# Tile shapes and order of the small fp32 products in a hybrid encoder trunk: stationary blocks of 64 and 32 columns, and alternating row halves

**Trace summary.** How to read it: one execution, slowest core, us unless ns; L and a number is a source line. 1 busy time by engine, 2 the same in 40 slices (tenths; PEclk the granted TensorE clock), 3 DMA queues, 4 the chain that set the end, 5 groups by cost and what they waited for, 6 DMA issues and landing times.

```text
span 2847.9 us, 44052 instructions
## 1 busy us (share of the span) xinstructions
PE 2796.7 (98%) x15216; PEld 2274.7 (80%) x15216; DVE 1991.5 (70%) x2606; ACT 1596.1 (56%) x2274; POOL 316.1 (11%) x305
## 2 busy tenths in 40 slices
PE   8999999999999999999999999999999999999998
PEld 8998988888767777776899989888887777777766
DVE  4148884466488888888541579744855888888884
ACT  4324344343478888887432343442534888888874
POOL 1031000024001001010010300000431001000000
PEclk9999999999999999999999999999998999999999
DMA  6122222165599999999330222322746999999981
GB/s 195 37 56 66 66 78 79 58 189 201 192 342 386 386 386 386 385 381 346 112 93 26 70 64 65 85 77 67 211 163 220 357 385 386 387 386 385 383 306 52
DMA packets 309650, 604.93 MB, mean 212 GB/s; under 512 B 20076, under 2 KB 140940, under 8 KB 309392
## 3 DMA queue, kind: packets, MB, share of 16 engines
q1 hardware_dynamic: 297552, 564.01, 55.0%
q0 software_dynamic: 11968, 39.15, 5.4%
HBM read 546.45 MB, written 56.62 MB: 212 GB/s over the span
## 4 chain that ended last, share of the span: by engine, by line
PE 81%; issue 13%; DVE 4%; DVEq 1%; DMA 1%; ACT 0%; POOL 0%; POOLq 0%; SPq 0%; ACTq 0%
PE PS L1925 20%; PE PS L1927 20%; PE PS L1926 20%; PE PS L1954 13%; PE PS L1905 3%; PE PS L2146 1%; PE PS L2270 1%; PE PS L2160 1%; PE PS L2189 1%; PE PS L2203 1%; DVE rA L1445 1%; PE PS L2180 1%; DVE flo L1321 1%; DVE s L1435 1%; DMA xe<-h_rows,idxT 0%
## 5 line engine op out<-in xcount | busy, mean ns | idle before, releaser
L1316 DVE TENSOR_TENSOR wlo<-raw,whi 128x1024 fp32r<-128x1024 f32 (+2 forms) x872 | 1027.0, 1220 | 356.2 <-ACT whi L858 348.0
L858 ACT ACTIVATE whi<-raw 128x1024 fp32r<-128x1024 f32 (+2 forms) x872 | 889.3, 1046 | 313.7 <-PE PS L1927 303.3
L1954 PE MATMUL PS<-hT,fhi 128*128 128x512 f32 (+1 forms) x2048 | 453.0, 343 | 0.7
L1925 PE MATMUL PS<-whi,xeT 128*96 128x512 f32 x1024 | 406.9, 397 | 2.6 <-DVE xeT L1326 2.6
L1927 PE MATMUL PS<-whi,xeT 128*96 128x512 f32 x1024 | 405.1, 396 | 0.0
L1926 PE MATMUL PS<-wlo,xeT 128*96 128x512 f32 x1024 | 403.4, 394 | 0.0
L1925 PE MATMUL PS<-whi,hT 128*128 128x432 f32 (+1 forms) x960 | 361.0, 376 | 1.7 <-DVE hT L1326 1.4
L1926 PE MATMUL PS<-wlo,hT 128*128 128x432 f32 (+1 forms) x960 | 356.4, 371 | 0.0
L1927 PE MATMUL PS<-whi,hT 128*128 128x432 f32 (+1 forms) x960 | 356.4, 371 | 0.0
L1954 PEld LDWEIGHTS PS<-hT,fhi 128*128 128x128 f32 x2048 | 316.2, 189 | 44.8 <-issue 2.1
L1954 PE MATMUL PS<-hT,flo 128*128 128x512 f32 (+1 forms) x1024 | 264.1, 339 | 0.0
(11 more groups left out here) (289 smaller groups left out, 3631.8 us busy)
## 6 DMA issues: line engine op xcount, KB each, us to landing
raw<-in_w_gate_e SPq DMA_DIRECT2D x256, 512.0 KB, 8.9
raw<-in_w_up_e SPq DMA_DIRECT2D x256, 512.0 KB, 8.0
raw<-in_w_down_e SPq DMA_DIRECT2D x256, 512.0 KB, 8.9
raw<-in_w_in SPq DMA_DIRECT2D x64, 512.0 KB, 4.3
raw<-in_w_in SPq DMA_DIRECT2D x48, 432.0 KB, 4.5
gate_logits<-raw SPq DMA_DIRECT2D x32, 384.0 KB, 2.7
gate_logits<-fout SPq DMA_DIRECT2D x32, 384.0 KB, 2.7
gates<-gate_logits SPq DMA_DIRECT2D x32, 384.0 KB, 5.5
```

The source lines that it names most:

```text
L858: A(whi[slot % SPLIT][:, 0:w], raw[slot][:, 0:w], ACT.Copy).then_inc(s_hi, 1)
L1316: V.tensor_tensor(wlo[j % SPLIT][:, 0:w], raw[j % slots][:, 0:w], whi[j % SPLIT][:, 0:w].bitcast(F32), ALU.subtract).then_inc(s_lo, 1)
L1925: nc.tensor.matmul(out, x[0], w[0], start=first, stop=False)
L1954: m = nc.tensor.matmul(PS[:, bb, 0:(t1 - t0) * 128], w[wn], x[xn](t0, t1), start=first and p == 0, stop=last and p == 2)
```

**Old kernel.**

| what | value |
|---|---|
| time, median of 3 runs | 2843.73 us (2843.72 to 2848.23) |
| time of the profiled execution | 2849.69 us |
| its span | 2847.9 us |
| PE busy | 2796.7 us (98%), 15216 instructions |
| PEld busy | 2274.7 us (80%), 15216 instructions |
| DVE busy | 1991.5 us (70%) |
| ACT busy | 1596.1 us (56%) |
| granted TensorE clock, mean | 0.991 |
| chain of waits by engine | PE 81%, issue 13%, DVE 4%, DVEq 1%, DMA 1% |

**Task.**

```python
# A and C, for each head and each block of 128 queries
p = jax.nn.softmax(s, axis=-1).astype(v.dtype)
o = jnp.einsum('bkgqs,bskd->bqkgd', p, v)

# GLA, chunks of 64 tokens, 4 heads of 64, forwards and backwards
b_last = b[:, :, -1]                     # sum of log_a over a chunk
att = jnp.einsum('bcihd,bcjhd->bchij', q * jnp.exp(b - b_mid), k * jnp.exp(b_mid - b))
o_intra = jnp.einsum('bchij,bcjhe->bcihe', jnp.where(tri, att, 0.0), v)
o_inter = jnp.einsum('bcihd,bchde->bcihe', q * jnp.exp(b), prev)

# router, before the choice of tokens by each expert
aff = jax.nn.softmax((hf @ w_router).astype(F32), axis=-1)
```

**Change tried.** It touches five products, and leaves what they compute as it was.

- L2054, probability times value of A and C: the stationary block of 128 columns (the queries) becomes two of 64, which write partitions 0 to 63 and 64 to 127. Both blocks of one block of keys follow each other.
- L2108, the sums of a chunk: the stationary block of 128 columns becomes four of 32.
- L2160, the GLA's products of keys and queries: the two halves of 64 rows alternate, instead of four products of one half and then four of the other.
- L2180 and L2189, the GLA's output: the full products are cut into two stationary blocks of 64 columns and are all issued first; the products with the state follow them all, with the two row halves alternating. Before, both kinds alternated in four groups.
- L2270, the router: the stationary block of 128 columns becomes four of 32.

```diff
@@ -2051,9 +2051,10 @@
                             pe.wait_ge(s_o, l * 12 + m // 4 - 1)
                         v0 = (VA if kind == "A" else VC) + 64 * (h // 2)
                         for k in range(nk):
-                            mm = nc.tensor.matmul(PS[:, 4 + (m // 4) % 2, h * HD:(h + 1) * HD],
-                                                  PT[:, m % 2, k * 128:(k + 1) * 128], u[:, k0 + k, v0:v0 + HD],
-                                                  start=k == 0, stop=k == nk - 1)
+                            for r in (0, 64):
+                                mm = nc.tensor.matmul(PS[r:r + 64, 4 + (m // 4) % 2, h * HD:(h + 1) * HD],
+                                                      PT[:, m % 2, k * 128 + r:k * 128 + r + 64],
+                                                      u[:, k0 + k, v0:v0 + HD], start=k == 0, stop=k == nk - 1)
                         mm.then_inc(s_pv, 1)
                     if n in F_UNITS and F_UNITS.index(n) % 4 == 0:
                         gate_step(l, F_ATT + F_UNITS.index(n) // 4, 0, 2)
@@ -2105,8 +2106,10 @@
                         nc.tensor.matmul(PS[:, 1, :], zlT[:], w3[:], start=True, stop=True).then_inc(s_g[2], 1)
                     if n >= 1:
                         for k in range(4):
-                            mm = nc.tensor.matmul(PS[:, 0, 128 + 2 * k:130 + 2 * k], la[:, m, k * 128:(k + 1) * 128],
-                                                  cst[:, K_IND:K_IND + 2], start=True, stop=True)
+                            for r in range(0, 128, 32):
+                                mm = nc.tensor.matmul(PS[r:r + 32, 0, 128 + 2 * k:130 + 2 * k],
+                                                      la[:, m, k * 128 + r:k * 128 + r + 32],
+                                                      cst[:, K_IND:K_IND + 2], start=True, stop=True)
                         mm.then_inc(s_g[5], 1)
                     if n < NT:
                         gate_step(l, F_GLA + n, 1 if n else 3, 6)
@@ -2154,9 +2157,9 @@
                         pe.wait_ge(s_h[5], l * NT + n)
                         if n < NT:
                             pe.wait_ge(s_h[1], l * NT + n + 1)
-                        for par in range(2):
-                            g = slice(64 * par, 64 * par + 64)
-                            for k in range(4):
+                        for k in range(4):
+                            for par in range(2):
+                                g = slice(64 * par, 64 * par + 64)
                                 mm = nc.tensor.matmul(PS[:, par, k * 128:(k + 1) * 128],
                                                       TT[g, 1, k * 128:(k + 1) * 128], TT[g, 0, k * 128:(k + 1) * 128],
                                                       start=True, stop=True)
@@ -2172,20 +2175,23 @@
                         if n >= 2:
                             pe.wait_ge(s_h[9], l * NT + n - 1)
                         ga, gb = TILE_GROUP[m]
-                        for par in range(2):
-                            g = slice(64 * par, 64 * par + 64)
-                            for p in range(2):
-                                h = 2 * p + par
-                                ob = PS[:, (5, 2)[par], p * HD:(p + 1) * HD]
-                                mm = nc.tensor.matmul(ob, both[:, par, p * 128:(p + 1) * 128],
-                                                      u[:, m, VD + h * HD:VD + (h + 1) * HD],
-                                                      start=True, stop=False, skip_group_check=True)
-                                for d in range(2):
-                                    k = 2 * d + p
-                                    for c in range(2):
-                                        ch = 2 * m + c
-                                        if ch == (2 * ga if d == 0 else 2 * gb - 1):
-                                            continue
+                        for p in range(2):
+                            for c in range(2):
+                                for par in range(2):
+                                    h = 2 * p + par
+                                    nc.tensor.matmul(PS[64 * c:64 * c + 64, (5, 2)[par], p * HD:(p + 1) * HD],
+                                                     both[:, par, p * 128 + 64 * c:p * 128 + 64 * c + 64],
+                                                     u[:, m, VD + h * HD:VD + (h + 1) * HD],
+                                                     start=p == 0, stop=False, skip_group_check=True)
+                        for p in range(2):
+                            for d in range(2):
+                                k = 2 * d + p
+                                for c in range(2):
+                                    ch = 2 * m + c
+                                    if ch == (2 * ga if d == 0 else 2 * gb - 1):
+                                        continue
+                                    for par in range(2):
+                                        g = slice(64 * par, 64 * par + 64)
                                         mm = nc.tensor.matmul(
                                             PS[64 * c:64 * c + 64, (5, 2)[par], p * HD:(p + 1) * HD],
                                             TT[g, 2, k * 128 + 64 * c:k * 128 + 64 * c + 64],
@@ -2267,8 +2273,9 @@
 
                     pe.wait_ge(s_thi, l * TPL + (T_N1 + 2 * t + 2 + 2))
                     for k in range(KT):
-                        mm = nc.tensor.matmul(routed(t // 4)[:, t % 4, :], h2t[t % 4][:, k, :],
-                                              wr[:, k, :], start=k == 0, stop=k == KT - 1)
+                        for r in range(0, 128, 32):
+                            mm = nc.tensor.matmul(routed(t // 4)[r:r + 32, t % 4, :], h2t[t % 4][:, k, r:r + 32],
+                                                  wr[:, k, :], start=k == 0, stop=k == KT - 1)
                     mm.then_inc(s_rt, 1)
 
                 def norm1_t(t):
```

**Outcome.** The edit saved 1.3% of the run time.

| what | before | after |
|---|---|---|
| time, median | 2845.98 us (2843.72 to 2848.88, 4 runs) | 2808.82 us (2807.88 to 2809.86, 4 runs) |
| span of the profiled execution | 2847.9 us | 2808.1 us |
| PE busy, instructions | 2796.7 us, 15216 | 2753.6 us, 16720 |
| DVE busy | 1991.5 us | 1986.0 us |
| granted TensorE clock, mean | 0.991 | 0.993 |

The ratio of after to before is 0.9869, with a 95% interval of 0.9852 to 0.9886: 37 us less. In the later runs beside the experiments the kernel before gathers in two clusters, 2843 to 2846 us and 2847 to 2851 us, so a difference of two single profiled spans (39.8 us here) is uncertain by about 4 us, and the medians are to be used; even the median of the kernel before came out at 2845.1 us in one set of runs and at 2847.76 us in the other.

A forecast was written before the change was run, and what follows sets the result against it. PE was taken to bound every touched stage. GLA output -18.6 us, L2160 -7, chunk sums +3.4, router +1.6 and probability times value +6 gave -15 us, so 2829 us, range 2806 to 2852.

The forecast's parts named there:

- the saving in the GLA: GLA over 12 tiles: output from 2.96 to 1.4 us a tile, -18.6 us; alternating row halves at L2160, -7 us.
- chunk sums and router: Blocks of 32 columns: chunk sums 0.79 to 1.07 us, +3.4 us; router 1.69 to 1.82 us, +1.6 us.
- a visit of n narrow instructions: One stay of PE's queue in narrow-block products, priced at 0.32 us for its two shape switches plus 0.0235 us per instruction.
- That PE bounds the touched stages and savings reach the end: Attention and GLA: PE's records leave almost no gap, so what its queue saves or gains goes nearly whole to the end.
- the price of a visit: Probability times value, per unit: four key blocks 0.74 to 0.70 us, three 0.56 to 0.60, two 0.37 to 0.51.
- the sum over the visits: Probability times value, 96 units (32 of four key blocks, 16 of three, 48 of two): +6 us in all.
- The switch of about 0.16 us: Each change of tile shape between small and full instructions, read from the GLA's output groups, costs about 0.16 us.
- The strongest way to the other side: 64-column blocks over all 128 rows do not overlap and 96 attention visits pay switches in full, +31 us: 2859 us.

**Why the prediction missed: one price, taken from 64 columns, was used for 32.**

The kernel went from 2845.98 to 2808.82 us, 37 us less. Forecast were 15 us less, from 2843.73 to 2829 us, with a range of 2806 to 2852 us that holds the result. The direction and the saving in the GLA held. The forecast saving was less than half of the measured one, mainly by the price of blocks of 32 columns: 20 of the 22 us that are missing were lost there, and 6 more in probability times value; that single runs add up to more than the joint one is told below.

**The main cause of the miss: chunk sums and router, forecast +5 us, measured -15 us.** The step read: "a visit of n narrow instructions costs about 0.32 + 0.0235n us". The 23.5 ns came from products of 64x64 in which two column halves alternate, and it was used for blocks of 32 columns with four quarters alternating. These cost 10.5 ns (0.67 us for the router's 64, where 1.82 us were forecast and a block of 128 columns had taken 1.69 us). With the blocks of 32 columns in router and chunk sums alone the kernel took 2830.07 us against 2845.1. The shape alone does not do it: with the same 64 instructions in the router, but one quarter's eight products ahead of the next quarter's, a tile took 1.83 us (28.6 ns each) and the whole kernel 0.9997 of the time before. The alternation of the quarters is what makes the gain, 1.83 to 0.67 us. It is no full overlap: at 28.6 ns a quarter's 16 instructions would take 0.46 us. Whether quarters in turn are held by the array's columns or by the place in PSUM that neighbours in the queue then add to, no run parts. Of the 15 us some 2.4 are the granted clock (below), and not all that a tile saves reaches the end: 12 x (1.69 - 0.67) + 12 x (0.79 - 0.36) would be 17.4 us, but behind the router's product of the fifth tile PE now waits 1.4 us in one layer and 1.8 us in the other for VectorE, and the chunk sums' stretch becomes only 1.9 to 2.0 us shorter in each layer.

The Trainium skill, "TensorE: Matmul & The Clock Gate", section "LDWEIGHTS (loading the stationary operand)", has a weight load cost its number of columns divided by 1.2, in ns, whatever its rows. An estimate from that is 107 ns for 128 columns and 27 ns for 32. The measured 93 to 106 ns and, in turn, 28.6 ns lie near it. The same page, in "Part 3: Packing small matmuls — row/col tiling", says that a load overlaps with matmuls in flight only when its row group differs. The measurement here is otherwise: all quarters use all 128 rows, and 64 of these instructions still took 0.67 us in place of 1.83 us when only their columns differed from one to the next.

**That PE bounds the touched stages and savings reach the end: held in the main, not in the attention.** With the GLA's changes alone the kernel took 2818.24 us against 2845.1 (27 us less), with the blocks of 32 columns in router and chunk sums alone 2830.07 (15 us less), with the two blocks of 64 columns in probability times value alone 2845.36 (nothing). The three add up to 42 us, and the joint change gives 37. The clock accounts for most of the gap: the profiled kernel before was granted 1.2 GHz for 3.4 us at 600 us and again at 757 us, which costs it about 2.4 us. The kernels with only the GLA's changes and with only the blocks of 32 columns each escape both stretches and so count these 2.4 us twice, while the kernel with all changes escapes the first and has one like the second at 739 us, which leaves it about 1.1 us of the 2.4. Each kernel was profiled once, so how often this happens is open.

**The GLA: held.** The forecast took off 18.6 us for its output and 7 us for the alternating row halves, 25.6 in all. By the traces a tile's output falls from 2.78 to 1.28 us and its products of keys and queries from 1.64 to 1.09 us, of which the products in front of them take back 0.08; over 12 tiles that makes 23.6 us, and the run of it alone gained 27 us (23 to 32), with the clock's 2.4 us in it. One sum was off: the output was put at four times 0.74 = 2.96 us a tile, where the trace before has 2.78 us.

**Probability times value: the price of a visit held, the sum over the visits did not.** Forecast were +6 us, measured was nothing clear of noise, 0.3 us inside an interval of -1.7 to +4 us. The two ends were seen as priced: the units of four key blocks gained 0.05 us on average (forecast 0.04), those of two lost 0.13 us (forecast 0.14). But over a layer's attention the loss was 0.4 us where 3 were forecast. The losses were added up as if PE set the time everywhere. In the kernel before it does not: at four places of a layer the first product of a piece of the gate projection starts 0.14 to 0.15 us after ScalarE has emptied the bank of the piece before, so the time of that product is set by ScalarE, and a lag of PE is in part swallowed there. At these four places 0.8 us of the lag go, 0.4 us of it at one (before, ScalarE's copy ends at 383.84 us and the product starts at 383.99 us; with the narrow blocks 384.57 and 384.71 us). The places of the rest are not shown.

**The switch of about 0.16 us: held where it could be tested.** With the full products cut to 64 columns but left in four groups, a group of 12 instructions still took 0.65 us, and the kernel gained only 7 us (5 to 10), of which 2.8 are the change and about 2.4 the clock.

**The strongest way to the other side** (halves over all 128 rows do not overlap, 2859 us) did not come: with the halves of probability times value alternating the kernel took the time of before, and with all key blocks of one half ahead of the other half's it took 2855.07 us against 2847.76.

**What to carry to other kernels.**

When few moving columns make the weight load the limit, cut the stationary block into column parts and let neighbours in the queue take different parts; price each width and order from a row of its own, as the 23.5 ns of alternating halves did not carry over to alternating quarters, which took 10.5 ns. Each change between such products and wider or differently placed ones costs about 0.15 us, so gather them: in visits of eight instructions the gain was eaten, visits of 32 and 64 took less than half of the time before (0.36 of 0.79 us, 0.67 of 1.69 us). The same cut without the alternation gave nothing. And when parts of a change, run alone, add up to more than the whole, compare the granted clock of each trace stretch by stretch: here about 2.4 us of two of the three parts were the clock's.

**What the runs showed of the hardware.**

- A block of 32 columns costs 28.6 ns an instruction in turn and 10.5 ns with four quarters alternating. The gain is 2.7 times, not four.
- Instructions of a part that is not the busiest are nearly free. In the GLA's output after, a tile with 24 instructions for the products with the state takes as long as one with 32; in the first, one column half has 16 of them as in the full tile, and the other half 8. Timeline of PE after:

```profile
519.80 0.68 PE L2195 MATMUL PS<-kvs,TT 64*64 64x64 f32 x24
...
534.04 0.69 PE L2195 MATMUL PS<-kvs,TT 64*64 64x64 f32 x32
```

- Row halves of 64 overlap less: 16 instructions of 128 columns went from 1.64 to 1.09 us by order alone, a third, not half.
- The granted clock follows small shifts in time. The kernel before, with PE busy for 9.98 of the 10 us up to 600 us, ran at 1.2 GHz from 600.0 to 603.4 us, and two kernels less than 0.6 us away from it at that point did so too; five kernels that reached the same work 1.8 us or more earlier, or 4.5 us later, stayed at 2.4 GHz and took 1.3 to 1.6 us less for it. What decides it is open.
- It also differed between two kernels with the same router. At 2170 to 2185 us, in the choice of tokens, the kernel before had a mean of 0.66 (1.2 GHz up to about 2180 us, then 2.4 GHz) and the one with probability times value alone 1.00. That stretch alone accounts for the 4 us by which their two spans differ (2847.9 and 2843.7 us); whether the change of the attention has any part in it is not shown. Busy time by stretch, first before (columns: stretch and its length in us, busy us of PE, PEld, DVE, ACT and POOL with their instructions, PEclk, DMA share, GB/s):

```profile
2170.00:2185.00 15.00, 15.00 (x55) 12.45 (x54) 7.56 (x28) 6.06 (x10) 0.00 (x0) 0.66 0.73 272
```

and then with probability times value alone:

```profile
2170.00:2185.00 15.00, 14.29 (x73) 11.61 (x72) 12.21 (x48) 9.31 (x15) 0.00 (x0) 1.00 0.97 365
```
